# Gain vectors of a decoder layer broadcast by DMA instead of by a TensorE product

## What was changed

The row `vecs`, its product on TensorE and VectorE's copies from PSUM are gone. The loads of GpSimd write the gains and the bias to all partitions, and `g12` to each of its heads, straight from the parameters in memory. The two sets of small loads become one with one semaphore, which TensorE awaits before the transposes of `brow` and VectorE before the rotary angles. Two memsets (`glrt`, `ones`) move behind the loads on GpSimd, ScalarE waits for all 20 constants before it writes `glrt`, and VectorE halves `glag` later, in place.

```diff
--- before.py
+++ after.py
@@ -46,8 +46,7 @@
 PROJ_BANKS = [4, 5, 6, 7, 4, 5, 6, 7, 6, 7, 6, 7]
 UNITS = [(0, 0, 0), (1, 0, 0), (0, 1, 0), (0, 1, 1), (1, 1, 0), (1, 1, 1)]
 QUARTERS = [(0, 0), (1, 0), (0, 1), (1, 1)]
-N_SMALL = 10
-N_LATE = 7
+N_SMALL = 19
 N_CONST = 20
 FILLER = -3e38
 MAGIC = 12582912.0
@@ -139,7 +138,6 @@
         gr = sb("gr", [P, NT, 512])
         rr = sb("rr", [P, NT, 12, DH])
         g12 = sb("g12", [P, 12, DH])
-        vecs = sb("vecs", [1, 4 * DH + DV + E])
         gt = sb("gt", [P, NT, 24 + RANK])
         grows = sb("grows", [DK, P])
         grows2 = sb("grows2", [UP_PIECES, UP_K * P])
@@ -216,7 +214,7 @@
 
         s = {n: ctx.enter_context(nc.semaphore("s_" + n)) for n in (
             "xin0 xin1 grows g1_full g1t xt_full xt ms_x rsx proj_full proj small const act dve rope sin "
-            "late rows_full gains glrw glrt_full glrt bias_full bias z_full absz e1 loga b_full bexp dec qd qdt_full qdt at_full ats "
+            "glrw glrt_full glrt bias_full bias z_full absz e1 loga b_full bexp dec qd qdt_full qdt at_full ats "
             "u_full sta sgr grg o_full gsq glaout kx_full kx post_full post tb h_full sigh hid ht_full hidt "
             "kc_full kcn kct_full kct gsg rn qt_full qt qr_ready qr_full qrt "
             "sc_full soft nmax pexp scaled pt_full pts pv_full cs_full csub cexp pc pct_full pct oc_half "
@@ -364,32 +362,30 @@
             pool.dma_start(grows2[:], norm2_g[0].rearrange("(j q) -> j q", j=UP_PIECES)).then_inc(s["grows"], 16)
             step(nc.gpsimd.memset(ident[:], 0.0))
             select(ident[:], ALU.not_equal, 1.0, 0, [[-1, P]], 1)
-            step(nc.gpsimd.memset(glrt[:], 1.0))
-            step(nc.gpsimd.memset(ones[:], 1.0))
             small = [
                 (wgate[0:RANK, :], gla_w_gate[0]),
                 (wgate[RANK:RANK + 1, :], gla_b_gate[0:1, :]),
                 (poss[:], positions[0].rearrange("(t p) -> p t", p=P)),
-                (vecs[:, 0:DH], nsa_q_norm_g[0:1, :]),
-                (vecs[:, DH:4 * DH], nsa_k_norm_g.rearrange("o b d -> o (b d)")),
-                (vecs[:, 4 * DH:4 * DH + DV], gla_norm_g[0:1, :]),
-                (vecs[:, 4 * DH + DV:], b_router[0:1, :]),
                 (brow[:], b_gate_up[0]),
                 (posl[:, 0, :], cmp_pos_k[0].rearrange("(c i) d -> c (i d)", i=2)),
                 (posl[:, 1, :], cmp_pos_v[0].rearrange("(c i) d -> c (i d)", i=2)),
-            ]
-            late = [
+                (g12[:, 0:HQ, :], nsa_q_norm_g[0:1, :].partition_broadcast(P).to_broadcast([P, HQ, DH])),
+                (g12[:, HQ:HQ + 2, :], nsa_k_norm_g[0, 1:2, :].partition_broadcast(P).to_broadcast([P, 2, DH])),
+                (g12[:, HQ + 2:HQ + 4, :], nsa_k_norm_g[0, 2:3, :].partition_broadcast(P).to_broadcast([P, 2, DH])),
+                (gk0[:], nsa_k_norm_g[0, 0, :].partition_broadcast(NCW)),
+                (glag[:], gla_norm_g[0].partition_broadcast(P)),
                 (w2[:, 0, :, :], split_k(cmp_w2_k[0])),
                 (w2[:, 1, :, :], split_k(cmp_w2_v[0])),
                 (wrt[:].rearrange("p (j i) e -> p j (i e)", i=UP_K), w_router[0].rearrange("(j p i) e -> p j (i e)", p=P, i=UP_K)),
+                (brt[:], b_router[0].partition_broadcast(P)),
             ] + [(bdn[r * E:(r + 1) * E, :], b_down[0][:, 512 * (r % 2):512 * (r % 2) + 512]) for r in range(4)]
-            assert len(small) == N_SMALL and len(late) == N_LATE
             pool.wait_ge(s["stage0"], 16)
             pool.wait_ge(s["ms_x"], 2)
             for dst, src in small:
                 pool.dma_start(dst, src, allow_slow_non_contiguous=True).then_inc(s["small"], 16)
-            for dst, src in late:
-                pool.dma_start(dst, src, allow_slow_non_contiguous=True).then_inc(s["late"], 16)
+            assert len(small) == N_SMALL
+            step(nc.gpsimd.memset(glrt[:], 1.0))
+            step(nc.gpsimd.memset(ones[:], 1.0))
 
             step(nc.gpsimd.memset(tri[:], 1.0))
             select(tri[:], ALU.is_ge, 0.0, 0, [[1, P]], -1)
@@ -470,7 +466,7 @@
             evac(0)
             evac(1)
             evac(2)
-            act.wait_ge(s["const"], 3)
+            act.wait_ge(s["const"], N_CONST)
             act.wait_ge(s["glrt_full"], 1)
             nc.scalar.copy(glrt[0:RANK, :], banks[0][0:RANK, 0:S]).then_inc(s["glrt"], 1)
             evac(3)
@@ -710,15 +706,6 @@
             for i in range(RD // 2):
                 last = V.memset(invf[:, i:i + 1], float(np.exp(np.float32(-math.log(THETA)) * np.float32(2 * i) / np.float32(RD))))
             link(last)
-            dve.wait_ge(s["rows_full"], 1)
-            heads = banks[3][:, 0:4 * DH].rearrange("p (b d) -> p b d", d=DH)
-            V.tensor_copy(g12[:, 0:HQ, :], heads[:, 0:1, :].to_broadcast([P, HQ, DH]))
-            for b in range(2):
-                V.tensor_copy(g12[:, HQ + 2 * b:HQ + 2 * b + 2, :], heads[:, 2 + b:3 + b, :].to_broadcast([P, 2, DH]))
-            V.tensor_copy(gk0[:], banks[3][0:NCW, DH:2 * DH])
-            V.tensor_copy(brt[:], banks[3][:, 4 * DH + DV:4 * DH + DV + E])
-            V.tensor_scalar(glag[:], banks[3][:, 4 * DH:4 * DH + DV], 0.5, None, ALU.mult).then_inc(s["gains"], 1)
-            dve.wait_ge(s["gains"], 1)
             dve.wait_ge(s["small"], 16 * N_SMALL)
             posf = rope[:, 4, 0, 0:NT]
             link(V.tensor_copy(posf, poss[:]))
@@ -734,9 +721,9 @@
             V.tensor_copy(iota_f[:], iota_i[:])
             V.memset(hid[:], 0.0)
             V.tensor_scalar(mcneg[:], mc01[:], 1.0, -NEG, ALU.subtract, ALU.mult)
-            dve.wait_ge(s["late"], 16 * N_LATE)
             V.tensor_tensor(wrt[:], wrt[:], bc(gt2[:, DK:2 * DK], E), ALU.mult)
-            link(V.tensor_scalar(w2[:], w2[:], 0.5, None, ALU.mult))
+            V.tensor_scalar(w2[:], w2[:], 0.5, None, ALU.mult)
+            link(V.tensor_scalar(glag[:], glag[:], 0.5, None, ALU.mult))
 
             z = banks[2][:].rearrange("p (t n) -> p t n", t=NT)
             dve.wait_ge(s["absz"], 1)
@@ -1171,8 +1158,6 @@
             last.then_inc(s["glrt_full"], 1)
             project(3)
             pe.wait_ge(s["small"], 16 * N_SMALL)
-            pe.wait_ge(s["const"], 4)
-            mm(banks[3][:, 0:4 * DH + DV + E], ones[0:1, :], vecs[:], start=True, stop=True).then_inc(s["rows_full"], 1)
             for k in range(2 * FF // P):
                 rows = brow[:].rearrange("e (a q i) -> e a i q", q=P, i=DN_K)[:, k // DN_K, k % DN_K, :]
                 last = tp(banks[1][:, k * E:(k + 1) * E], rows, ident[0:E, 0:E])
@@ -1183,7 +1168,6 @@
             last.then_inc(s["z_full"], 1)
             project(4)
             pe.wait_ge(s["proj"], 4)
-            pe.wait_ge(s["gains"], 1)
             for c in range(2):
                 for ti in range(NT):
                     last = tp(banks[3][:, (2 * c + ti) * P:(2 * c + ti + 1) * P], kv[:, ti, c * P:(c + 1) * P], ident[:])
@@ -1483,7 +1467,6 @@
                 last = tp(banks[6][:, ti * P:(ti + 1) * P], gates4[:, ti, 0:ROUNDS * E], ident[:])
             last.then_inc(s["gt_full"], 1)
             pe.wait_ge(s["gtt"], 1)
-            pe.wait_ge(s["late"], 16 * N_LATE)
             gated_bias()
             turn(0)
             last_step = pe.value_load(rounds_i[0:1, 0:1], min_val=E - 1, max_val=ROUNDS * E - 1)
```

## The program it belongs to

```python
def rms_norm(t, g):
    tf = t.astype(jnp.float32)
    y = tf * lax.rsqrt(jnp.mean(tf * tf, axis=-1, keepdims=True) + EPS) * g.astype(jnp.float32)
    return y.astype(t.dtype)
...
    q = rms_norm(q.reshape(B, S, NSA_HEADS, dh), q_norm_g)
    kc = rms_norm(compress_blocks(kv(k_c), cmp_pos_k, cmp_w1_k, cmp_w2_k), k_norm_g[0])
    ks = apply_partial_rope(rms_norm(kv(k_s), k_norm_g[1]), positions)
    kw = apply_partial_rope(rms_norm(kv(k_w), k_norm_g[2]), positions).transpose(0, 2, 1, 3)
...
    o = rms_norm(o, norm_g).reshape(B, S, GLA_WIDTH)
...
        h = rms_norm(x, norm1_g[l])
        proj = h @ w_in[l]
        ...
        x = x + jnp.concatenate([nsa_out, gla_out], axis=-1) @ w_out[l]
        h2 = rms_norm(x, norm2_g[l])
        x = x + moe_ffn(h2, w_router[l], b_router[l], w_gate_up[l], b_gate_up[l], w_down[l], b_down[l])
```

## The kernel as it stood

| | |
|---|---|
| median of 3 executions | 1131.05 us (1130.16 to 1133.04) |
| the profiled execution | 1130.16 us, span 1128.4 us, mean granted clock 0.994 |
| TensorE busy | 1079.8 us (96%) |
| VectorE, ScalarE, GpSimd busy | 292.7, 148.5, 15.1 us |
| DMA | 425.89 MB, mean 377 GB/s |
| chain that ended last | DMA 48%, TensorE 46%, VectorE 3% |

### Its profile

One profiled execution on the slowest core, in us unless ns is written; L12 is line 12 of the kernel. 1 busy time (PEld: TensorE's weight loads), 2 busy tenths in 40 slices (PEclk: granted clock), 3 DMA queues, 4 the chain that ended last, 5 costly groups with the idle time before them and its releaser, 6 DMA issues.

```text
span 1128.4 us, 13625 instructions
## 1 busy us (share of the span) xinstructions
PE 1079.8 (96%) x5506; PEld 492.3 (44%) x5506; DVE 292.7 (26%) x666; ACT 148.5 (13%) x290; POOL 15.1 (1%) x43
## 2 busy tenths in 40 slices
PE   7999999999999999999999999999999999999997
PEld 5554556444444444444444444443444444333442
DVE  1464433222222222222222221112222221222222
ACT  1343322100000000000000000000000000000001
POOL 5000000000000000000000000000000000000000
PEclk9999998999999999999999999999999999999999
DMA  9922253799999999999999999999999999999996
GB/s 319 312 75 75 76 223 149 310 428 428 428 427 429 429 428 429 429 429 429 428 427 429 429 428 429 429 429 429 428 427 429 429 428 429 429 429 429 427 428 275
DMA packets 42655, 425.89 MB, mean 377 GB/s; under 512 B 4788, under 2 KB 9968, under 8 KB 17776
## 3 DMA queue, kind: packets, MB, share of 16 engines
q1 hardware_dynamic: 42000, 424.85, 89.9%
q0 software_dynamic: 640, 0.83, 0.3%
HBM read 424.62 MB, written 1.05 MB: 377 GB/s over the span
## 4 chain that ended last, share of the span: by engine, by line
DMA 48%; PE 46%; DVE 3%; issue 1%; ACT 1%; SPq 0%; POOL 0%; DVEq 0%; ACTq 0%; POOLq 0%
DMA stage<-in_w_gate_up 45%; PE bank L1431 20%; PE bank L1440 7%; PE bank L1105 5%; PE bank L1421 4%; PE bank L1358 2%; DMA stage<-in_w_down 2%; PE bank L1463 2%; PE bank L1455 1%; PE bank L1393 1%; DMA grows<-in_norm_g 0%; PE bank L1161 0%; PE bank L1144 0%; DVE pb L809 0%; DVE st L813 0%
## 5 line engine op out<-in xcount | busy, mean ns | idle before, releaser
L1431 PE MATMUL bank<-stage,xs 128*64 128x512 f32 x2048 | 451.4, 595 | 26.4 <-DMA stage<-in_w_gate_up 24.6
L1431 PEld LDWEIGHTS bank<-stage,xs 128*64 128x64 f32 x2048 | 142.0, 137 | 330.7 <-issue 273.6
L1440 PE MATMUL bank<-stage,actf 128*64 128x512 f32 x1024 | 227.0, 595 | 0.1
L1017 DVE COPY gu<-bank 128x512 f32<-128x512 f32 x32 | 37.8, 1180 | 422.1 <-PE bank L1431 422.1
L1421 PEld LDWEIGHTS bank<-onehot,xr 128*128 128x128 f32 x1024 | 123.3, 196 | 26.1 <-issue 26.1
L1440 PEld LDWEIGHTS bank<-stage,actf 128*64 128x64 f32 x1024 | 70.6, 137 | 131.3 <-issue 128.3
L1421 PE MATMUL bank<-onehot,xr 128*128 128x64 f32 x1024 | 127.3, 283 | 0.0
L607 ACT COPY gu<-bank 128x512 f32<-128x512 f32 x32 | 37.5, 1173 | 445.1 <-PE bank L1431 445.1
L1105 PE MATMUL bank<-stage,xt 128*128 128x512 f32 (+1 forms) x192 | 86.1, 602 | 1.0 <-DVE xt L701 1.0
L1463 PE MATMUL bank<-ys,pgt 64*128 64x512 f32 x256 | 63.6, 615 | 1.0 <-ACT ys L612 1.0
L1040 DVE TENSOR_TENSOR pgr<-iota_f,posm 128x256 f32<-128x256 f32 x32 | 13.7, 428 | 188.2 <-PE bank L1448 188.2
(11 more groups left out here) (293 smaller groups left out, 428.9 us busy)
## 6 DMA issues: line engine op xcount, KB each, us to landing
stage<-in_w_gate_up SPq DMA_DIRECT2D x128, 2048.0 KB, 22.9
stage<-in_w_down SPq DMA_DIRECT2D x62, 2048.0 KB, 22.8
stage<-in_w_in SPq DMA_DIRECT2D x5, 2048.0 KB, 21.4
stage<-in_w_out SPq DMA_DIRECT2D x2, 2048.0 KB, 8.3
stage<-in_w_down SPq DMA_DIRECT2D x4, 1024.0 KB, 21.9
stage<-in_cmp_w_k SPq DMA_DIRECT2D x1, 2048.0 KB, 23.5
stage<-in_cmp_w_v SPq DMA_DIRECT2D x1, 2048.0 KB, 18.8
stage<-in_w_in SPq DMA_DIRECT2D x1, 1120.0 KB, 7.5
```

The source lines that it names most:

```text
L1017: V.tensor_copy(gu[:, 1, :].rearrange("p (i q) -> p q i", i=DN_K), up_banks[1][:].rearrange("p (q i) -> p q i", i=DN_K)).then_inc(s["gu_lo ...
L1431: last = mm(up_banks[a][b * CAP:(b + 1) * CAP, :], xs[:, k, :], w[:, kk, FF * a + 512 * b:FF * a + 512 * (b + 1)], start=k == 0, stop=k == ...
L1440: last = mm(down_bank[b * CAP:(b + 1) * CAP, :], actf[:, kk, j, :], w[:, kk, 512 * b:512 * (b + 1)], start=j == 0 and kk == 0, stop=j == D ...
```

## On the chip

The kernel now needs 0.91% more time.

The changed kernel took 1139.46 us (median of 5 executions, 1138.93 to 1143.65) against 1131.05 us before (median of 5, 1129.23 to 1133.04). The ratio is 1.0091, with a 95% interval of 1.0067 to 1.0113: slower by 7.6 to 12.8 us. The profiled execution has a span of 1141.3 us against 1128.4 before; it is one of the longer ones, and its clock was low for longer.

The account below looks back on a forecast made before the run. TensorE and the results it waits for were taken to set the pace; removing the product gave 1131.05 - 0.9 = 1130.1, say 1130.0 us, with VectorE's savings and the added loads counting nothing; range 1126.8 to 1132.6 us.

Parts of the forecast that it names:

- time in the front to pass whole to the end: Ahead of SyncE's first expert loads, which wait for TensorE to free buffers: each microsecond gained should reach the end whole.
- 201 us: In SyncE's timeline, the predicted time of its first expert loads, before which the weight stream does not reach full pace.
- the price of the broadcast loads: GpSimd's added gain loads, about 0.45 MB: landing near 29 to 31 us, before TensorE's wait at 35.0 us, so not binding.
- The issue: On GpSimd's queue: loads take 0.5 to 0.8 us each to issue, with the issue end near 22 us.
- strongest contrary case: Short rows queue behind weights, land near 40 us; a 5 us TensorE stall gives 1135 us; slower by over 0.3%: 0.09.
- Joining the two sets of loads: TensorE waits for all 19 loads before the biases, first at 35.0 us; landing near 29 to 31 us, not binding.
- The product taken off the chain: One-row product of the gains in TensorE's unbroken work from 28.25 to 47.6 us: removing it saves 0.89 us.
- if the clock held: From 39 to 43 us, fewer small products may keep the clock: 1.9 us more saved over 16 matmuls, to 1128.2 us.

## Review

### Why the prediction was wrong

**Main cause.** The changed kernel is slower because one of its loads reads the same 256-byte row of memory 1,024 times, and while these reads hold the 16 DMA engines, the weight stream that shares them nearly stops. That load took 16.2 us to land. Packets of 4,096 bytes, which take 0.16 to 0.3 us elsewhere, took up to 3.8 us, 59 of them more than 1 us; from 20 to 28 us the engines moved 26 GB/s instead of 335. With every broadcast reading different rows, as many and as long, the kernel took 1128.66 us, ratio 0.9979 to the kernel before; with the query gain alone read 128 times instead of 1,024, it took 1128.56 us, ratio 0.9995. The changed kernel took 1139.46 us, ratio 1.0091.

**How it reaches the end.** SyncE's issue of the input weights took 34.92 us instead of 21.77, and the last weights of the key and value compression, its next loads, were issued at 46.95 us instead of 35.14 and landed after 20.7 us instead of 18.8, at 67.7 us instead of 53.9. The compression product that reads them started at 58.2 us before the change and at 67.7 after it. At the next projection behind it (69.40 before, 79.26 after) the kernel is 9.9 us behind, within the measured loss of 7.6 to 12.8 us. The prediction took time in the front to pass whole to the end, and these 9.9 us did. The spans of the two profiled executions differ by 12.9 us; the other 3.0 came later, where the granted clock from 80 to 235 us was 0.94 against 0.97. One reading under that step was wrong: the first expert loads are issued from 112.7 us on, and 201 us is where the loop over the experts issues its first.

**The step that failed: the price of the broadcast loads.** The prediction took 5 to 7 us to landing from other small loads, added one or two microseconds for the widest broadcast, put the last landing at 29 to 31 us, and concluded that nothing in the added loads would bind. The last small load landed near 40.5 us. Its sum also held no term for what these loads do to the weights beside them, and that term is the one that costs: the compression weights landed 13.8 us later, and TensorE waited 3.42 us for them on top of its earlier wait. The rows it went by came from loads that read each byte once. The issue was estimated well: GpSimd was done with the last at 21.4 us (22 predicted), and the query's took 0.94 us. How long GpSimd took to issue a load said nothing here of how long the load took.

**The other side was seen, with the direction reversed.** The prediction's strongest contrary case had the short rows queue behind the weight stream, land near 40 us and stall TensorE 5 us, for 1135 us, and held it unlikely. Landing (40.5 us) and stall (5.65 us) came out near these figures, by luck, as the mechanism was another: the broadcasts held up the weights, not the other way round, and the visible stall is not what costs: with a semaphore of its own for the loads that TensorE needs first, the stall ahead of the biases was gone, and the kernel still took 1144.14 us (ratio 1.0117), as TensorE then waited 10.18 us for the compression weights. The wait at the biases lay in the shade of the later one, and splitting the wait did not mend the loss.

The Trainium skill, "DMA: Bandwidth & Descriptors", section "Queues, rings and completion order", says that each DMA engine takes turns between the queues that have work for it, a whole packet at a time. By that rule one weight packet passes for each slow packet of the other queue. The trace of the changed kernel agrees. In the stretch from 20 to 24 us (packets, MB, share of 16 engines):

```profile
q0 software_dynamic: 17, 0.07, 83.7%
q1 hardware_dynamic: 18, 0.04, 3.9%
```

From 24 to 28 us it is 18 packets against 19. The two queues pass as many packets each, but those of GpSimd's queue take nearly all the time.

**Joining the two sets of loads** was judged harmless, and by itself it is: the kernel before with one joined set took 1128.37 us, ratio 0.9983 (0.9967 to 0.9999).

**The product taken off the chain** was sized at 0.89 us, with 1.9 us more if the clock held. Where the query gain is loaded once for each partition, both showed in the profile: the granted clock from 38 to 49 us was 1.00 where it had been 0.84, the 16 matmuls there took 7.08 us instead of 8.78, and ScalarE's next step came at 45.45 us instead of 47.57. Of these 2.1 us, still there at 67 us, the timing shows little: the ratio is 0.9995 (0.9981 to 1.0008), -2.1 to +0.9 us. In that profile the clock was at 1.2 GHz for 17.1 us, all of it behind 80 us, against 13.7 us in the profile before, of which 10.2 lay there; what moves these stretches was not tried. An estimate can take the clock out: the span of each execution times its mean granted clock. On average it gives 1121.3 us for the kernel before, 1120.6 with the query gain loaded once, and 1120.4 with the broadcasts reading different rows. That is 0.7 to 0.9 us, the size forecast for the product; but the kernel before with one joined set comes to 1121.7, so that differences of 0.4 us arise without it.

**The clock after the stall.** With TensorE idle for 5.65 us, the clock from 38 to 49 us was 0.53, and the 16 matmuls took 9.03 us instead of 8.78. This too lies ahead of the wait for the weights, so that it costs nothing more. The half of the compression product that starts after the 3.42 us wait ran mostly at the lower clock as well (0.64 granted from 68 to 74 us), 5.93 us where its second half took 3.59: by this, an estimated 2.3 us of the loss.

**Still open.** The broadcast form of the load alone is not the cause, as 128 reads of the query gain's row landed in 5.8 us. Whether it is the one row, or a small region of memory, that is slow to be read by 16 engines at once, whether a load from SyncE's queue would do the same, and at what number of reads between 128 and 1,024 the slowness sets in, was not tried. With the query gain loaded once for each partition, 6 packets still took more than 1 us, presumably those of the two key gains, 256 reads of a row each, at no cost that the time shows.

### What to carry to other kernels

Count how often a broadcast load reads one row, and not its bytes alone: 1,024 reads of one row cost this kernel 8 to 13 us, as many bytes from different rows cost nothing, and neither did 128 reads. So read a row once for each partition, and let an idle engine make the copies within a partition (0.6 us on VectorE here). Before putting a load beside a weight stream, ask what the stream loses while its engines are held; look at GB/s beside the busy share, since engines that are 84% busy at 26 GB/s are held up by slow packets. When a stall appears in a trace, look for the next wait behind it before pricing it: here removing the visible one gave nothing back, and the loss left only with the load that caused both.

### What the runs showed of the hardware

A packet of 4,096 bytes that reads one 256-byte row 16 times took 3.1 us (median of the 59 slow ones). That is 194 ns for each read on one engine, and by estimate, with 16 engines at it at once, about 12 ns for each read in all. From different rows such a packet took 0.23 us in the median, 14 ns for each row on one engine. The slow packets hold up the queue of another issuing engine as well. SyncE's issue instructions themselves stretched from 21.77 to 34.92 us for five loads, so a long issue in a timeline can mean that the engines behind it are held.
